# A fixed-order decoder trunk on eight cores: VectorE's order and the weights' slots in the first feed-forward, and the loads ahead of the second

**Trace summary.** One profiled execution on the slowest core, in us unless ns is written; L12 is line 12 of the kernel. 1 busy time (PEld: TensorE's weight loads), 2 busy tenths in 40 slices (PEclk: granted clock), 3 DMA queues, 4 the chain that ended last, 5 costly groups with the idle time before them and its releaser, 6 DMA issues.

```text
span 665.1 us, 8078 instructions; the slowest of 8 cores (653.6 to 665.1 us)
## 1 busy us (share of the span) xinstructions
PE 596.9 (90%) x3031; PEld 484.7 (73%) x3031; DVE 494.4 (74%) x622; ACT 311.9 (47%) x429; POOL 187.9 (28%) x188
## 2 busy tenths in 40 slices
PE   0798998989999999797989979999999997999993
PEld 0676887879999788585768758778766655877872
DVE  3988586676766776568987668886976765999886
ACT  1734545645554552532433314342424545777771
POOL 8200163869798864101112121110000000000000
PEclk9999989999999999899999979999999998999998
DMA  7999733434433583679999998997876960899970
GB/s 191 275 296 299 234 127 102 127 130 154 159 127 99 187 292 121 207 237 294 329 320 323 303 301 264 318 318 274 262 249 179 250 241 26 287 329 342 342 281 32
DMA packets 42102, 153.48 MB, mean 231 GB/s; under 512 B 4256, under 2 KB 16576, under 8 KB 32080
## 3 DMA queue, kind: packets, MB, share of 16 engines
q1 hardware_dynamic: 33488, 123.25, 57.5%
q0 software_dynamic: 8576, 29.73, 14.5%
HBM read 152.44 MB, written 0.52 MB: 230 GB/s over the span
## 4 chain that ended last, share of the span: by engine, by line
PE 55%; DVE 18%; DMA 13%; ACT 5%; issue 5%; SPq 4%; DVEq 0%; ACTq 0%
PE ps L495 14%; PE ps L497 13%; PE ps L496 13%; DMA ada_raw<-in_ada_w 7%; DVE w_lo L1407 5%; ACT w_hi L1065 3%; DMA ada<-in_ada_w 2%; PE ps L991 2%; DMA w_raw<-in_w_dn 2%; SPq L421 2%; DMA x_c<-in_xt 2%; PE ps L685 2%; PE ps L756 1%; DVE acc L1725 1%; PE ps L975 1%
## 5 line engine op out<-in xcount | busy, mean ns | idle before, releaser
L1407 DVE TENSOR_TENSOR w_lo<-w_raw,w_hi 128x2048 fp32r<-128x2048 f32 (+1 forms) x77 | 182.2, 2372 | 35.7 <-ACT w_hi L1065 35.4
L1065 ACT ACTIVATE w_hi<-w_raw 128x2048 fp32r<-128x2048 f32 (+1 forms) x77 | 144.7, 1895 | 19.7 <-PE ps L497 13.7
L495 PE MATMUL ps<-w_hi,ht_hi 128*128 128x512 f32 x280 | 115.6, 413 | 10.0 <-DVE w_lo L1407 5.4
L497 PE MATMUL ps<-w_hi,ht_lo 128*128 128x512 f32 x280 | 110.9, 396 | 0.0
L496 PE MATMUL ps<-w_lo,ht_hi 128*128 128x512 f32 x280 | 110.5, 395 | 0.0
L1980 POOL TENSOR_TENSOR acc<-acc,ada_raw 128x1024 f32<-128x1024 f32 x32 | 79.8, 2494 | 10.8 <-DMA acc<-in_ada_b 8.5
L495 PEld LDWEIGHTS ps<-w_hi,ht_hi 128*128 128x128 f32 x280 | 53.4, 191 | 22.5 <-DVE w_lo L1407 6.5
L2000 POOL DMA_DIRECT2D ada_raw<-in_ada_w x48 | 25.9, 539 | 151.0 <-DVE acc L1725 92.1
L495 PE MATMUL ps<-w_hi,ft_hi 128*128 128x512 f32 x128 | 52.7, 412 | 12.9 <-DVE w_lo L1407 9.2
L497 PEld LDWEIGHTS ps<-w_hi,ht_lo 128*128 128x128 f32 x280 | 53.4, 191 | 12.1
L496 PEld LDWEIGHTS ps<-w_lo,ht_hi 128*128 128x128 f32 x280 | 53.5, 191 | 10.9 <-issue 0.7
(11 more groups left out here) (293 smaller groups left out, 1244.9 us busy)
## 6 DMA issues: line engine op xcount, KB each, us to landing
w_raw<-in_w_gu SPq DMA_DIRECT2D x44, 1024.0 KB, 10.7
ada_raw<-in_ada_w POOLq DMA_DIRECT2D x48, 512.0 KB, 8.6
w_raw<-in_w_dn SPq DMA_DIRECT2D x22, 1024.0 KB, 10.4
ada_raw<-in_ada_w SPq DMA_DIRECT2D x32, 512.0 KB, 3.4
ada<-in_ada_w SPq DMA_DIRECT2D x8, 1024.0 KB, 14.7
w_raw<-in_w_qkv SPq DMA_DIRECT2D x5, 1024.0 KB, 6.4
w_raw<-in_w_o SPq DMA_DIRECT2D x4, 1024.0 KB, 7.6
wo<-in_w_o SPq DMA_DIRECT2D x4, 1024.0 KB, 17.7
```

The lines of the kernel that those rows point to most:

```text
L495: pe.matmul(out, stat[0], mov[0], start=first, stop=False, skip_group_check=True)
L497: return pe.matmul(out, stat[1], mov[0], start=False, stop=last, skip_group_check=True)
L1065: act.activation(w_hi[SLOT[n]][:, 0:width], land[LAND[n]][:, 0:width], ACT.Copy).then_inc(w_rounded, 1)
L1407: dve.tensor_tensor(w_lo[SLOT[n]][:, 0:width], land[LAND[n]][:, 0:width], w_hi[SLOT[n]][:, 0:width].bitcast(F32), ALU.subtract).then_inc(w ...
```

**Timings so far.**

| what | before |
|---|---|
| time, median of 3 (range) | 663.09 us (661.52 to 663.23) |
| the profiled execution | 666.9 us, span 665.1 us, cores 653.6 to 665.1 us |
| granted TensorE clock of the cores | 0.982 to 0.991 |
| busy PE / DVE / ACT / POOL | 596.9 / 494.4 / 311.9 / 187.9 us |
| DMA | 153.48 MB, 231 GB/s over the span |
| low halves of weight tiles (L1407, DVE) | 77, 182.2 us, 2372 ns each |
| high halves of weight tiles (L1065, ACT) | 77, 144.7 us, 1895 ns each |
| conditioning sums on VectorE (L1725) | 41.0 us for the 32 in one group, 1280 ns each |

**Task.**

```python
def swiglu(h, w_gate, w_up, w_down):
    return (jax.nn.silu(h @ w_gate) * (h @ w_up)) @ w_down

cond = jax.nn.silu(c)
for i in range(DEPTH):                       # DEPTH = 2
    mod = (cond @ ada_w[i] + ada_b[i])[:, None, :]
    sh_m, sc_m, g_m, sh_f, sc_f, g_f = jnp.split(mod, 6, axis=-1)
    h = x * (1.0 + sc_m) + sh_m
    ...
    y = mla_mixer(h, ...) if i % 2 == 0 else swa_mixer(h, ...)
    x = layer_norm(DEEPNORM_ALPHA * x + g_m * y, ln_mix_g[i], ln_mix_b[i])
    h = x * (1.0 + sc_f) + sh_f
    y = swiglu(h, ffn_w_gate[i], ffn_w_up[i], ffn_w_down[i])
    x = layer_norm(DEEPNORM_ALPHA * x + g_f * y, ln_ffn_g[i], ln_ffn_b[i])
```

**Change tried.** In the first feed-forward the high and low halves of a block's tiles are made in another order against the other work of ScalarE and VectorE: tiles 11 and 12 (the gate/up tiles of block 1) are rounded before the feed-forward, the first gate/up tile of block b+1 right behind the down tile at the start of block b, the second ahead of step 2b+1's product. The sums are taken two at a time in the odd steps, ahead of `rest_ft`, the low half of the transposed product. The slots of `w_hi` and `w_lo` (the last element of each entry of the list) rotate from another start. In the second feed-forward the slots rotate over three for all tiles, where the gate/up tiles had two and the down tile the third; the third tile is rounded before the feed-forward by ScalarE; 18 small products are put ahead of it on TensorE; and the order of the last loads (`LATE_LOADS`) puts its first four tiles ahead of parts 1 to 3 of w_o1. The last tile of w_qkv lands elsewhere, and a pair of rows is loaded later.

```diff
     return FOLD_MM[f] + (fold_parts(f) if part is None else part + 1)
 
 
-ADA_FIRST = [0, 0] + [1] * 19 + [0]
+ADA_FIRST = [0, 0] + [0, 2] * 9 + [0, 1]
 ADA_THEN = [0, 0] + [2, 1] * 9 + [2, 0]
 
 
...
             order += [("w_gu", (0, b, 0)), ("w_gu", (0, b, 1))]
         if b:
             order += [("w_dn", (0, b - 1))]
-    out += [(name, idx, TW, (0, RING + 2, 2)[m] if m < 3 else (m - 3) % 4) for m, (name, idx) in enumerate(order)]
-    out += [("w_qkv", (k,), TW, slot) for k, slot in ((4, RING + 3), (5, 2))]
+    out += [(name, idx, TW, (0, RING + 2)[m] if m < 2 else (1, 2, 0, 3)[(m - 2) % 4]) for m, (name, idx) in enumerate(order)]
+    out += [("w_qkv", (k,), TW, slot) for k, slot in ((4, RING + 3), (5, RING))]
+    order = []
     for b in range(NF + 1):
         if b < NF:
-            out += [("w_gu", (1, b, 0), TW, 0), ("w_gu", (1, b, 1), TW, 1)]
+            order += [("w_gu", (1, b, 0)), ("w_gu", (1, b, 1))]
         if b:
-            out += [("w_dn", (1, b - 1), TW, 2 if b < NF else 0)]
-    return out
+            order += [("w_dn", (1, b - 1))]
+    return out + [(name, idx, TW, m % 3) for m, (name, idx) in enumerate(order)]
 
 
 W = weight_tiles()
...
 
 
 EXTRA = 3
-WO1_AFTER = {}
 FFN1 = WT["w_gu", 1, 0, 0]
 LAND = [n % RING for n in range(FFN1)]
 
 Q_PLACES = [LAND[n] for n in (WT["w_dn", 0, NF - 1], WT["w_qkv", 4], WT["w_qkv", 5])]
 LAND += [[4, 3, *Q_PLACES, 5][n % (RING + EXTRA)] for n in range(len(W) - FFN1)]
-WO1_AFTER.update({FFN1 + 2: 1, FFN1 + 3: 2, FFN1 + 4: 3})
+
+LATE_LOADS = [("w", 2), ("w", 3), ("w", 1), ("w", 0), ("wo1", 1), ("wo1", 2), ("w", 4), ("w", 5), ("wo1", 3)]
 LANDED = [LAND[:n + 1].count(LAND[n]) for n in range(len(W))]
 
 
...
         sprob = at("sprob", [P, 2, GRP, 2 * P], F32, 40)
         sp_t = at("sp_t", [P, 2, 2, BANK], F32, 64)
         wo1 = [at(f"wo1_{m}", [P, TW], F32, kib) for m, kib in enumerate((72, 100, 80, 92))]
-        wq_last = at("wq_last", [P, TW], F32, 112)
+        wq_last = at("wq_last", [P, TW], F32, 32)
         bo_rows = at("bo_rows", [P, D], F32, 168)
 
         w_hi = [hi_ring[:, k, :] for k in range(RING)] + [at("w_hi3", [P, TW], F32R, 112)[:], at("w_hi4", [P, TW], F32R, 112)[:], at("w_hi5", [P, TW], F32R, 132)[:]]
...
                 elif place == RING:
                     sp.wait_ge(ht_split[1], 4)
                 elif place == RING + 1:
-                    sp.wait_ge(gu_mm, 2 * NF)
+                    sp.wait_ge(skv_mm, 2)
                 elif place == RING + 2:
                     sp.wait_ge(sq_mm, 4)
                 src = A[name]
...
                 src = A["w_o1"][:, m // 2].rearrange("i p (x a n) -> a p x i n", x=2, a=2)[m % 2]
                 sp.dma_start(wo1[m][:].rearrange("p (x i n) -> p x i n", x=2, i=2), src).then_inc(wo1_in[m][0], 16)
 
-            for n in range(len(W)):
+            for n in list(range(FFN1)) + list(range(FFN1 + 6, len(W))):
                 for s in ADA_LOADS.get(n, ()):
                     load_ada(s)
                 load_w(n)
...
                     for k in range(4):
                         load_wq(k)
                     load_wo1(0)
-                if n in WO1_AFTER:
-                    load_wo1(WO1_AFTER[n])
+                    for kind, m in LATE_LOADS:
+                        load_w(FFN1 + m) if kind == "w" else load_wo1(m)
             for i in range(2):
                 sp.wait_ge(out_ok, i + 1)
                 sp.dma_start(A["out"][:, half(i)], ht[0][:, half(i)]).then_inc(stored, 16)
...
                 fold_gate(3, i, ps[:, 2 + i, :])
             keep_clock(16, 5)
             h_transposes(0, 2, 4, 2)
+            keep_clock(18, 6)
             feed_forward(1)
 
 
...
                     return dense_mm, DN["V", 2 * idx[0] + 1, 3] + 1
                 if name == "w_o":
                     return (wo_used, idx[0] + 1) if idx[0] < 3 else (y_mm[1], 2)
+                if name == "w_gu" and idx == (0, NF - 1, 1):
+                    return sq_mm, 4
+                if name == "w_dn" and idx == (0, NF - 2):
+                    return y2_mm, 2 * WKV
                 if name == "w_gu":
                     layer, b, k = idx
                     done = NF * layer + b + 1
                     return (gu_mm, done + (NF if layer else b + 1)) if k else (gu_half, done)
                 if name == "w_dn":
                     layer, b = idx
-                    return ff_used, 2 * NF + b + 1 if layer else 2 * b + 2 + (b == NF - 2)
-                return y2_mm, 2 * WKV
+                    return ff_used, 2 * NF + b + 1 if layer else 2 * b + 2
 
             def split(n):
                 if n >= len(W):
...
                     b, t = divmod(u, nt)
                     if layer == 0 and t == 0 and 0 < b < NF:
                         split(WT["w_dn", 0, b - 1])
+                        if b + 1 < NF:
+                            split(WT["w_gu", 0, b + 1, 0])
                     if u:
                         round_ft(u - 1)
                     if u == nt * NF:
                         break
                     n = GN[layer]["U", u]
+                    if layer == 0 and t and 0 < b < NF - 1:
+                        split(WT["w_gu", 0, b + 1, 1])
                     if layer and b == NF - 1:
                         split(WT["w_dn", 1, b])
-                    if layer and b + 1 < NF:
+                    if layer and 0 < b < NF - 1:
                         split(WT["w_gu", 1, b + 1, 0])
                     if layer == 0 and u == 2 * NF - 1:
                         split(WT["w_qkv", 5])
...
                     if layer == 0:
                         if u == 0:
                             round_ht(1, 0, 2)
-                        if b + 1 < NF:
-                            split(WT["w_gu", 0, b + 1, t])
-                        elif t == 0:
+                        if b == NF - 1 and t == 0:
                             split(WT["w_dn", 0, b])
                             split(WT["w_qkv", 4])
                     else:
...
                 act.wait_ge(fold_mm, i + 1)
                 act.activation(gate[0][:, half(i)], ps[:, 4 + i, :], ACT.Copy).then_inc(fold_free, 1)
             root(0, 0)
+            split(11)
             round_ht(0, 0, 6)
+            split(12)
             root(1, 0)
             feed_forward(0)
 
...
             round_ht(1, 1, 2)
             query_transposed(0)
             keys_transposed()
-            split(WT["w_gu", 1, 0, 0])
             window_exponentials(0)
             window_previous(0)
             window_exponentials(1)
             query_transposed(1)
+            split(WT["w_gu", 1, 0, 0])
             window_out(0)
             window_previous(1)
             window_exponentials(2)
...
                 act.wait_ge(fold_mm, folded(("G", 3), i))
                 act.activation(gate[1][:, half(i)], ps[:, 2 + i, :], ACT.Copy).then_inc(fold_free, 1)
             root(0, 2)
+            split(WT["w_gu", 1, 1, 0])
             round_ht(0, 2, 4)
             act.activation(std[:, 1:2], consts_in[:, 2:3], ACT.Silu)
             feed_forward(1)
...
                                              ALU.mult, ALU.add).then_inc(ada1_used, 1)
 
                 for u in range(nt * NF + layer):
-                    if layer == 0 and u % 2 == 0 and 0 < u < 2 * NF:
-                        split(WT["w_dn", 0, u // 2 - 1])
+                    b, t = divmod(u, nt)
+                    if layer == 0:
+                        if t == 0 and b:
+                            split(WT["w_dn", 0, b - 1])
+                            if b + 1 < NF:
+                                split(WT["w_gu", 0, b + 1, 0])
+                        done = sum(ADA_FIRST[:u] + ADA_THEN[:u])
+                        for k in range(done, done + ADA_FIRST[u]):
+                            add_ada1(k)
                     if u:
                         rest_ft(layer, u - 1)
                     if u == nt * NF:
                         break
-                    b, t = divmod(u, nt)
                     n = GN[layer]["U", u]
+                    if layer == 0 and t and 0 < b < NF - 1:
+                        split(WT["w_gu", 0, b + 1, 1])
                     if layer == 0:
                         if u - 1 in FOLD_AFTER:
                             f = FOLD_AFTER[u - 1]
                             for i in range(fold_parts(f)):
                                 src = ps[:, 4 + GN[0]["F", f, i] % 3, :]
                                 gate_out(f[1], i, src, gu_free) if f[0] == "G" else column_factors(f[1], src, gu_free)
-                        done = sum(ADA_FIRST[:u] + ADA_THEN[:u])
-                        for k in range(done, done + ADA_FIRST[u]):
-                            add_ada1(k)
                     if layer and b == NF - 1:
                         split(WT["w_dn", 1, b])
                     if layer and b + 1 < NF:
...
                     if layer == 0:
                         if u == 0:
                             ht_out(1, 0, 2)
```

(8 more changed lines are left out.)

**Forecast.** It took TensorE and the full DMA queues as two limits at once. From 663 us it took 6.5 (waits), 1 (clock) and 1 (second feed-forward), and added 1 (w_o1 loads): 655.5 us, range 648.5 to 663.

**Effect.** Run time went down by 0.65%.

The changed kernel took 659.11 us (median; 657.28 us at the lowest) against 663.09 us for the kernel before: a ratio of 0.9935 with a 95% interval of 0.9908 to 0.9963. It is faster, by about half of what was forecast. (Two of its five executions, at 674.6 and 677.4 us, had one die at a lower clock and are left out of the ratio; the median of the other three is 658.62 us.)

A forecast was written before the change was run, and what follows sets the result against it.

The forecast's parts named there:

- TensorE's waits for low halves are what can be won: First feed-forward: TensorE's idle time is mostly 13.2 us in nine waits for VectorE's low halves; most of it can go.
- half of 13.2 us of waits would come back, 6.5 us: First feed-forward: 6.5 us of low-half waits regained, the rest held back for full DMA queues and sums late for data.
- 1 us of clock would come back in that stage: First feed-forward, 370 to 410 us: TensorE's clock at 0.92 and 0.91 loses 3.4 us, of which 1 is regained.
- the load order would cost the window 1 us because w_o1's parts are used late: Window attention: w_o1 parts come behind four megabytes of weights but are used late, so 1 us is charged.
- the second feed-forward gives 1 us: Second feed-forward: clock at 0.93 loses 1.7 us; eighteen small products and the third tile's own slot regain 1 us.
- The case against: First feed-forward: full DMA queues delay paired sums 3 to 4 us, ScalarE waits for tiles 11 and 12; 668 us.

**Why the prediction was right in its direction and nearly twice too high in its gain.**

The forecast was 655.5 us (648.5 to 663), 7.6 us less than before; measured were 659.11 us, 4.0 us less. **The main cause of the outcome: the first feed-forward became 7.7 us shorter (223.3 to 215.6 us, median of eight cores), and the window attention behind it 5.2 us longer (68.4 to 73.6 us), for the most part because part 3 of w_o1, now queued behind one more weight tile, landed 22.1 us after its issue in place of 18.2.** The second feed-forward gave 1.8 us.

- **That TensorE's waits for low halves are what can be won: right.** Their median over the cores fell from 9.5 to 1.0 us.
- **That half of 13.2 us of waits would come back, 6.5 us: the sum was right by two errors.** 13.2 us was the wait of the slowest core; the median core had 9.5. And I held half back for the full DMA queues, where nearly all of it went: the earlier splits also ask for data earlier, and from 290 to 310 us the queues carried 331 to 342 GB/s on the eight cores where they had carried 245 to 268. A DMA share of 1.00 in one stretch was no floor while others of the stage stood at 0.83 and 0.86.
- **That 1 us of clock would come back in that stage: wrong, none did.** The granted clock over it was 0.98 to 1.00 before and 0.98 to 0.99 after.
- **That the load order would cost the window 1 us because w_o1's parts are used late: the step that failed; it cost 5.2 us.** I looked at the four tiles put ahead of parts 1 to 3, and not at the one that decided: the sixth tile, now ahead of part 3. (Parts 1, 2 and 3 stood behind three, four and five tiles of that feed-forward before, and behind four, four and six after.) VectorE waited 1.8 to 3.6 us for the part on every core. TensorE was idle behind it, and its clock fell to half for 3.4 or 6.8 us, another 1.3 to 2.9 us. With 16 small products in the idle time and part 3 just as late (3.6 us), the clock stayed full on the one core that met this wait, and its stage took 71.6 us in place of 73.2 and 74.7; in the executions without them all 16 cores that waited 2.9 us or more had half clock behind the wait.

  Order is not the whole of it. The tile's own passage is 2.5 us of landing, on every core, and it is gone when part 3 is issued ahead of it: then 7 of 24 cores waited 1.7 to 3.3 us, where with the part behind the tile 37 of 56 waited 1.5 us or more; and five cores that were at full clock and hardly waited took 68.3 or 68.4 us for the stage, as before. The other 2 us are part 3 itself, which landed 4.9 us behind the load ahead of it in place of 3.0; in nine other executions the median was 2.8 to 5.7 us whatever the order, and what sets it stays open. Some 0.7 us of the stage are neither: three cores had a stretch of half clock 20 us ahead of the wait.
- **That the second feed-forward gives 1 us: right in kind, it gave 1.8.** The clock in its first 24 us rose from 0.93 to 1.00 and its wait of 2.2 us for `ht_lo` is filled. Which of the small products, the slots and the early tile did it was not taken apart.
- **The case against, two sums ahead of each odd step's remainder and ScalarE held up ahead of the first norms:** the first came true in small, one wait for `ft_lo` at the end of the stage, 0.5 us before and 2.8 us after, 0 to 1.3 us with the sums put back. The second did not: the stage began at 256.4 us before and 256.8 after (means).

Of the 7.7 us, the gate/up splits ahead of the product are worth 2.5 us (218.1 us with them put back, against 215.6; 3.5 us in TensorE's waits), and rounding the two tiles of block 1 ahead of the stage removes a wait of 1.7 us. The places of the sums show no gain. The other 2 to 3 us were in no single part: the wait of 0.8 to 3.6 us near 385 us, behind a sum whose data was late, stayed away whichever one part was undone (in two of these three cases at a clock of about 0.9, which hides waits). It may be the parts together or the turned slots, which were not tried alone; this stays open.

**What to carry to other kernels.**

Read a load by when it must have landed, not by when it is used relative to its stage: on a queue that is served in order, the megabyte put ahead of this one cost it 2.5 us, and the traffic of the moment about as much. When a stage gets shorter, look next at the first wait behind it that a DMA ends, and count the clock that TensorE loses by idling: here 1.3 to 2.9 us beside a wait of 1.8 to 3.6 us. Take the size of a gain from the median core, not from the slowest one's page. Take a bundle of changes apart: one of these (the sums in pairs) brought nothing and added a wait of about 2 us. And time both orders of a load on the same chip, more than once: with the order unchanged this landing differed by 0.9 to 2.5 us between executions on one chip, as much as the move was to show.

**What the hardware showed that was not expected.**

On one chip of the experiments TensorE's granted clock stood at 0.81 for 140 us on end, with the engine busy all the time, while other cores of the same die ran at full clock. Stretches of the kernel with part 3 moved, first run, core 2 and then core 0:

```profile
300.00:440.00 140.00, 140.00 (x557) 115.02 (x556) 107.76 (x94) 49.06 (x48) 20.38 (x37) 0.81 0.93 295
```

```profile
300.00:440.00 140.00, 138.53 (x630) 111.90 (x629) 121.56 (x108) 56.20 (x55) 23.62 (x43) 1.00 0.99 327
```

Core 0 got through 630 products where core 2 got through 557, and its first feed-forward took 214.6 us against 235.0. Core 0 itself stood at 0.81 from 40 to 180 us and again from 580 to 640 us. The Trainium skill (TensorE: Matmul & The Clock Gate, "Seeing it yourself") describes a current limiter that takes a whole die to 13/16 of 2.4 GHz, which is 0.81; the level agrees, the whole die does not, since cores 0 and 1 ran at 1.00 here while cores 2 and 3 ran at 0.81 and 0.80. What moves together is the pair of cores: over all recorded executions the mean clocks of cores 0 and 1, 2 and 3, 4 and 5, 6 and 7 differ by at most 0.017, and those of two pairs of one die by up to 0.089. The profiled executions of the kernel before and of the changed kernel show no moment at 0.81. Such a stretch also hides the waits that a change removes: on the 28 cores of the experiments whose first feed-forward had a clock under 0.87, TensorE waited 0 to 0.6 us in all for low halves.
